# One expert instead of two fetched ahead of the routing in a hierarchical MoE encoder

### Which function is being tuned?

```python
def hier_route(t, w_rg, b_rg, w_re, b_re):
    g_prob = jax.nn.softmax((t @ w_rg + b_rg).astype(F32), axis=-1)
    g_idx = jnp.argmax(g_prob, axis=-1)
    g_p = jnp.max(g_prob, axis=-1)
    e_logits = (t @ w_re + b_re).astype(F32).reshape(-1, N_GROUPS, EXPERTS_PER_GROUP)
    in_group = jnp.take_along_axis(e_logits, g_idx[:, None, None], axis=1)[:, 0]
    e_prob = jax.nn.softmax(in_group, axis=-1)
    top_p, top_i = lax.top_k(e_prob, TOP_K)          # TOP_K = 2
    ...
# moe_forward: the 1024 (token, expert) pairs are sorted by expert; for each of 32 experts
    hid = jax.nn.silu(xb @ w_gate[e]) * (xb @ w_up[e])   # 1024 -> 512
    return hid @ w_down[e]                               # 512 -> 1024
# ... and each token sums its two results, weighted
```

### Which lines change?

The first body of a layer gets the order of the later ones: its second place has one window, and its second double stands at the fifth place. Only expert 0 is forced to the front. The weights of the second place are loaded once the ranks are there, for the expert that the ranks name, and are issued ahead of the loads of the sorted rows.

```diff
-BODY = ((2, 0), (2, 1), (1, 0), (1, 1), (1, 2), (1, 3), (1, 4), (1, 5))
-LATER_BODY = ((2, 0), (1, 0), (1, 1), (1, 2), (2, 1), (1, 3), (1, 4), (1, 5))
+BODY = ((2, 0), (1, 0), (1, 1), (1, 2), (2, 1), (1, 3), (1, 4), (1, 5))
...
-            def first_loads(p):
+            def first_loads(p, e):
                 for k, s in enumerate(EXPERT_SLOTS[p]):
                     sp.wait_ge(*slot_free(l, s))
-                    sp.dma_start(expert_view(k, s), expert_source(k, slice(p, p + 1))).then_inc(exp_loaded[s], 16)
+                    sp.dma_start(expert_view(k, s), expert_source(k, e)).then_inc(exp_loaded[s], 16)
...
-            for p in range(2):
-                first_loads(p)
+            first_loads(0, slice(0, 1))
+            sp.wait_ge(ranks_ready, l + 1)
+            first_loads(1, bass.ds(sp.value_load(eidx[0:1, place(l, 0, 1)[1]], min_val=0, max_val=NE - 1), 1))
             sp.wait_ge(spread_done, 16 * 2 * TT * (l + 1))
             for b in range(NB):
                 if b >= NSTAGE:
                     sp.wait_ge(block_turned, 2 * (NB * l + b - NSTAGE) + 2)
                 sp.dma_start(blocks[:, b % NSTAGE, :], xbuf[b * P:(b + 1) * P, :]).then_inc(block_in[b % NSTAGE], 16)
-            sp.wait_ge(ranks_ready, l + 1)
             for p in range(2, 8):
                 loads(0, p, (0, 1))
...
             v(dve.tensor_scalar(keyadd[:, 0:1], keyadd[:, 0:1], 4096.0, None, ALU.add))
-            v(dve.tensor_scalar(keyadd[:, 1:2], keyadd[:, 1:2], 2048.0, None, ALU.add))
```

More of the change, by code:

```diff
@@ L115 @@
 NWIN = 10 * BODIES
-def body(j):
-    return BODY if isinstance(j, int) and j == 0 else LATER_BODY
 def place(l, j, p):
-    n, i = body(j)[p]
-    at = sum(x for x, _ in body(j)[:p])
+    n, i = BODY[p]
+    at = sum(x for x, _ in BODY[:p])
     r = 2 * j + i if n == 2 else 6 * j + NDOUBLE + i
@@ L130, in uses_before @@
 def uses_before(l, j, p, w):
-    return 5 * j + (NWIN * l + sum(x for x, _ in body(j)[:p]) + w) // 2
+    return 5 * j + (NWIN * l + sum(x for x, _ in BODY[:p]) + w) // 2
 def last_of(j):
@@ L164, in gate_freed @@
     before = max(q for q in range(8) if at[q] == s)
-    return 10 * j + (NWIN * l - sum(n for n, _ in LATER_BODY[before + 1:]))
+    return 10 * j + (NWIN * l - sum(n for n, _ in BODY[before + 1:]))
 def arrived_at(l, j, p):
@@ L577, in expert_source @@
                 return w[l, e].rearrange("e (p k) c -> p (e k) c", p=P)
-            def first_loads(p):
+            def first_loads(p, e):
                 for k, s in enumerate(EXPERT_SLOTS[p]):
                     sp.wait_ge(*slot_free(l, s))
-                    sp.dma_start(expert_view(k, s), expert_source(k, slice(p, p + 1))).then_inc(exp_loaded[s], 16)
+                    sp.dma_start(expert_view(k, s), expert_source(k, e)).then_inc(exp_loaded[s], 16)
             def loads(j, p, ks):
                 _, idx, W, _ = place(l, j, p)
-                freed = W - body(j)[p - 1][0]
+                freed = W - BODY[p - 1][0]
                 e = sp.value_load(eidx[0:1, idx], min_val=0, max_val=NE - 1)
```

### Where does the old version spend its time?

The page is one execution under the profiler, slowest core; times in us unless marked ns, Lnnn a source line. Parts: engine busy times, 40 slices in busy tenths (PEclk is TensorE's granted clock), DMA queues, the critical chain, the costliest instruction groups (busy, mean ns, idle before and its releaser), DMA issues.

```text
span 2245.9 us, 29655 instructions
## 1 busy us (share of the span) xinstructions
PE 2005.3 (89%) x10904; PEld 1262.5 (56%) x10904; DVE 823.7 (37%) x1714; ACT 701.7 (31%) x1341; POOL 42.0 (2%) x49
## 2 busy tenths in 40 slices
PE   7999999999598988999969999999976989899993
PEld 5977867789343333333359777678873433333331
DVE  3566565355531000000064757553654300000003
ACT  3357467361211111111133655644430111111111
POOL 0000000000100000000010000000001000000001
PEclk9999999999699999999979999999987999999997
DMA  7285311224569999999842121121336899999995
GB/s 234 94 280 177 113 39 65 86 76 150 225 244 421 427 427 428 429 429 428 360 155 76 50 82 60 55 76 61 127 151 262 355 429 427 428 429 428 429 428 208
DMA packets 97109, 552.97 MB, mean 246 GB/s; under 512 B 19873, under 2 KB 22305, under 8 KB 72097
## 3 DMA queue, kind: packets, MB, share of 16 engines
q1 hardware_dynamic: 78672, 491.12, 53.9%
q0 software_dynamic: 5520, 39.32, 5.0%
q10 hardware_dynamic: 12800, 20.98, 2.6%
HBM read 519.94 MB, written 52.43 MB: 255 GB/s over the span
## 4 chain that ended last, share of the span: by engine, by line
PE 72%; DMA 14%; DVE 7%; issue 4%; ACT 3%; POOL 1%; DVEq 0%; SPq 0%; ACTq 0%; POOLq 0%
PE bank L956 20%; DMA ring<-in_w_exp_up 12%; PE bank L694 9%; PE bank L695 9%; PE bank L696 9%; PE bank L970 8%; PE bank L768 3%; PE bank L803 3%; PE bank L957 1%; PE bank L817 1%; PE bank L964 1%; PE bank L705 1%; PE bank L813 1%; ACT wH L1112 1%; PE bank L928 1%
## 5 line engine op out<-in xcount | busy, mean ns | idle before, releaser
L957 PE MATMUL bank<-ring,xw 128*64 128x512 f32 x1280 | 584.8, 613 | 0.0
L956 PE MATMUL bank<-ring,xw 128*64 128x512 f32 x1024 | 471.7, 618 | 56.8 <-DMA ring<-in_w_exp_up 34.4
L1814 DVE TENSOR_TENSOR hid<-sg,bank 64x512 f32<-64x512 f32 x80 | 55.2, 691 | 822.4 <-ACT sg L1313 822.2
L956 PEld LDWEIGHTS bank<-ring,xw 128*64 128x64 f32 x1024 | 143.3, 142 | 348.7 <-issue 348.7
L970 PE MATMUL bank<-ring,hidT 128*64 128x512 f32 x640 | 290.9, 602 | 37.3 <-issue 36.8
L971 PE MATMUL bank<-ring,hidT 128*64 128x512 f32 x640 | 292.8, 605 | 0.0
L694 PE MATMUL bank<-wH,hH 128*128 128x256 f32 x832 | 237.9, 286 | 6.5 <-DVE hL L1595 3.3
L696 PE MATMUL bank<-wH,hL 128*128 128x256 f32 x832 | 234.9, 282 | 0.0
L695 PE MATMUL bank<-wL,hH 128*128 128x256 f32 x832 | 233.8, 281 | 0.0
L1313 ACT ACTIVATE sg<-bank 64x512 f32<-64x512 f32 x80 | 47.1, 588 | 577.4 <-PE bank L957 577.4
L694 PE MATMUL bank<-hH,wH 128*128 128x512 f32 x448 | 186.7, 417 | 3.2 <-ACT av L1075 2.6
(11 more groups left out here) (248 smaller groups left out, 2713.4 us busy)
## 6 DMA issues: line engine op xcount, KB each, us to landing
ring<-in_w_exp_up SPq DMA_DIRECT2D x64, 2048.0 KB, 18.7
ring<-in_w_exp_down SPq DMA_DIRECT2D x64, 2048.0 KB, 17.0
ring<-in_w_exp_gate SPq DMA_DIRECT2D x48, 2048.0 KB, 18.6
ring<-in_w_in SPq DMA_DIRECT2D x22, 2048.0 KB, 8.0
spare<-in_w_exp_gate SPq DMA_DIRECT2D x16, 2048.0 KB, 23.9
ybuf<-ysb ACTq DMA_DIRECT2D x160, 128.0 KB, 9.6
ring<-in_w_out SPq DMA_DIRECT2D x4, 2048.0 KB, 7.9
blocks<-xbuf SPq DMA_DIRECT2D x16, 512.0 KB, 6.8
```

The lines of the kernel that those rows point to most:

```text
L956: first = pe.matmul(bank[q][0:WIN, :], xw[q][:, k, :], g[:, k, :], start=(k == 0), stop=(k == KT - 1))
L957: last = pe.matmul(bank[q][WIN:P, :], xw[q][:, k, :], u[:, k, :], start=(k == 0), stop=(k == KT - 1))
```

### How long did it take before?

| what | value |
|---|---|
| median of 3 runs | 2247.59 us (2244.08 to 2249.04) |
| the profiled execution: its time, its span | 2248.14 us, 2245.9 us |
| busy: PE, DVE, ACT | 2005.3 us (89%), 823.7 us (37%), 701.7 us (31%) |
| loads of expert weights (gate 48 + 16, up 64, down 64) | 2048 KB each, 18.7, 23.9, 18.7 and 17.0 us from issue to landing |
| DMA over 1785 to 2190 us, the page's slices | 427 to 429 GB/s |
| windows computed (hid products) | 80, 40 a layer |

### Did it help?

Run time went up by 0.6%.

The changed kernel took 2259.08 us (median of 6 runs, 2255.44 to 2263.68) against 2247.52 us for the kernel before (6 runs, 2241.73 to 2249.04); the ratio is 1.006 with a 95% interval of 1.0045 to 1.0075, or +10 to +17 us. The profiled execution took 2260.09 us, its span is 2257.9 us, 12.0 us longer than before. Both layers have 40 hid products again, so the work is the same.

What follows compares the result with a forecast made beforehand. The flow of expert weights was taken as the bound. Sorted rows 12 us later, less 7 us of products and about 1 us given back, made +4 us a layer, +8 us over two: 2255 us, range 2245 to 2265.

Steps and rivals of the forecast that it cites:

- what sets the end: End of an expert stage: the moment the weight flow becomes unbroken plus unchanged bytes, at 14.7 us an expert.
- the gain of the single half block: Second place: one half block fewer removes 7.0 us of gate and up products, plus about 1 us given back.
- the 1 us given back: Behind the second place: the removed window's down products shorten later steps, closing small flow gaps, about 1 us.
- the delay of the sorted rows: Ahead of TensorE's first window: weights take 14.7 us, 2 or 3 fit into scatter latencies, so about 12 us later.
- the start of the flow: Loads waiting for the second place's window and the first expert's down products: 12 - 7 = 5 us later.
- the way to the other side: Scatter and weights overlap, rows share the queue: first window 4 or 5 us later, about 2242 us; faster by over 0.2%: 0.12.

### Why the prediction held, with one term too small

**The cause.** The changed kernel is 0.6% slower (2259.08 against 2247.52 us) because the 6.29 MB of the expert at the second place are issued ahead of the sorted rows, for which TensorE waits with nothing else to do. With the late weights alone, the two half blocks (windows of 64 rows) kept, the kernel took 2276.46 us, +29.6 against the 2246.84 us that the kernel before took beside it; with the single half block alone, the weights fetched early as before, it took 2230.99 us, -15.9. The sum, +13.7, is the changed kernel's loss, +11.6 by its medians and +13.5 by its ratio. That the place in the order costs it and not the lateness is shown by the same late loads issued behind the eight loads of sorted rows: the kernel took 2229.59 us, ratio 0.9933.

**Right within some microseconds: what sets the end.** The prediction took the end of an expert stage as the moment at which the weight flow becomes unbroken plus a fixed number of bytes. Six kernels bear it out in the main. The issue of the third place's down load, which marks that moment, moved over two layers by +14.4 us in the changed kernel, by -13.4 with the single half block alone, +28.8 with the late weights alone, -13.6 with them behind the sorted rows and +20.6 with them between scatter and rows; the kernels moved by +13.5, -14.6, +29.4, -15.1 and +19.1 us by their ratios, and by +12.0, -17.0, +28.1, -21.2 and +14.9 in the spans of the very executions that were traced. From that issue to the gather of the results it was 464 to 467 us in both layers of all six kernels, so the fixed part is fixed within 3 us.

**Right: the gain of the single half block.** It was put at 7.0 us of gate and up products a layer and 1 us given back behind them, 8 us. Alone it was worth 7.9 us a layer by the medians (15.9 / 2), 7.3 by the ratio. In its trace the down load of the third place came 6.3 and 7.1 us earlier in the two layers, and the stretch from there to the gather was 2.0 and 2.7 us shorter. In the changed kernel that stretch was 1.5 us shorter in layer 0 and 0.5 longer in layer 1, so the 1 us given back is no more than the spread of such stretches.

**Too small: the delay of the sorted rows.** The weights take 14.7 us at 428 GB/s; the prediction let 2 or 3 us of that vanish in the latencies around the scatter, without a measurement that sized it, and put the first window 12 us later. It was 15.5 us later in layer 1 (32.40 against 16.92 from the first scatter issue to the first transposes) and 15.6 in layer 0, and the late weights alone cost 14.8 us a layer in time. So nothing was hidden. While both transfers were under way the two queues moved equal numbers of packets (126 of weights, 127 of the scatter in 5 us), and as a packet of weights was four times as long (16 KB against 4 KB in the first 5 us of the mixture), the weights went first in effect: 1.80 MB against 0.45. The last 1.34 MB of the scatter then ran alone, and behind it came, as before, the latency of the first sorted block, 3.4 us. The Trainium skill, "DMA: Bandwidth & Descriptors", section "Queues, rings and completion order", states that an engine goes round between the queues that it has work for, a packet at a time; the trace's counts agree, with 88 to 89 and 126 to 127 packets. With 14.8 in place of 12 the sum is 14.8 - 8 = 6.8 us a layer, +14 us, where +11.6 to +13.5 was measured and the prediction's sum gave +8. The range, 10 us to either side, took in the miss of 3 us a layer.

**Right in one layer of two: the start of the flow.** The loads behind the second place's window were to move by 12 - 7 = 5 us in either layer. The third place's down load moved by 5.2 us in layer 0 and by 9.2 in layer 1. That layer 0 hit the 5 us is luck: its sorted rows were late by 15.6 us too, but the stretch from the first transposes to the next ones was 2.1 us shorter there than in the kernel before, and TensorE's lower clock behind the second window shorter too (0.50 granted over 646 to 648 in place of 634 to 640).

**Fell: the way to the other side.** The prediction's strongest rival supposed that scatter and weights overlap well and that the sorted rows share the queue with the weights instead of standing behind them, so that the first window moves by only 4 or 5 us. With the weights held back until the scatter was done, and still ahead of the rows, the first sorted block took 18.21 us to land instead of 3.24: 15.0 us more, as long as all the weights take.

### What carries over to other kernels?

Here a transfer issued early was not free, because what TensorE waited for shared the DMA engines with it and came behind it. Before a prefetch is placed, look in the trace for the stretch in which the compute engine is busy and the DMA share low, and put it right behind the last load of what that engine waits for. Here that place stood 18 us later (the weights' first issue came 21.7 us after the first scatter issue in place of 3.6, in layer 1) and took 6.29 MB for nothing, a difference of about 29 us for one line moved. When two queues run at once, estimate their shares of the bandwidth from the sizes of their packets and not as halves: here the scattered rows got a fifth (0.36 of 1.80 MB) beside the wide weight rows.

### What did the runs show that was not expected?

- The scatter's progress against weights is a question of packets: its 4 KB packets moved 1.13 MB over 1685 to 1690 us alone and 0.36 MB in the next 5 us beside 16 KB packets. So the scatter, which began first (1685.30 against 1688.93, though its eight issues run on to 1694.15) and had fewer bytes (4.19 against 6.29 MB), ended last.
- The late fetch behind the sorted rows was as good as the early one before the ranks: 0.9933 against 0.9935 of the kernel before.
- TensorE's clock moved the start of the flow by some microseconds, and not the same way in both layers. In layer 0 of the kernel before, the first transposes to the next ones, a window's products between them, took 13.6 us (604.57 to 618.14), with 0.84 granted over 610 to 620; in the changed kernel 11.5 us (618.15 to 629.62), with 0.91 over 620 to 630. This is not what a delay gives back: with the weights between scatter and rows the sorted rows were later still, and the same stretch took 13.5 us (622.43 to 635.92), with 0.50 granted as late as over 628 to 630. In layer 1 of the changed kernel TensorE stood idle over most of 1742 to 1746, waiting for VectorE's copy of the rows, and was then granted 0.50 over 1746 to 1750; the kernel before, after the same wait, was granted 0.50 only over 1730 to 1732. Why the level rose sooner in one than in the other no run shows. So the third place's down load moved by 5.2 us in layer 0 and 9.2 in layer 1, though the sorted rows were late by 15.6 and 15.5 us.
